# The first stage's small second products and its sum over tokens, computed from high and low parts on stacked partitions

**Profiler page.** One profiled execution on the slowest core, in us unless ns is written; L12 is line 12 of the kernel. 1 busy time (PEld: TensorE's weight loads), 2 busy tenths in 40 slices (PEclk: granted clock), 3 DMA queues, 4 the chain that ended last, 5 costly groups with the idle time before them and its releaser, 6 DMA issues. The chain is left out here.

```text
span 2087.9 us, 34006 instructions; the slowest of 8 cores (2060.3 to 2087.9 us)
## 1 busy us (share of the span) xinstructions
PE 1828.3 (88%) x13668; PEld 1320.7 (63%) x13668; DVE 1118.9 (54%) x1973; ACT 773.7 (37%) x1346; POOL 449.6 (22%) x315
## 2 busy tenths in 40 slices
PE   5999999999596899999999999898888599589688
PEld 3555666555253677777777777787776355366544
DVE  5666665566574655565665556645514442245442
ACT  3444444333441343344444344422202232345331
POOL 1111111101161433223322323313301022100010
PEclk8999888889798999999999999998855799699889
DMA  5433333356744322333232223425323720442141
GB/s 162 140 144 121 122 112 122 122 171 211 235 152 112 102 72 72 82 73 83 74 90 72 72 72 73 101 67 142 102 76 116 224 79 21 138 145 71 60 137 35
DMA packets 171816, 228.48 MB, mean 109 GB/s; under 512 B 56086, under 2 KB 96822, under 8 KB 171660
## 3 DMA queue, kind: packets, MB, share of 16 engines
q1 hardware_dynamic: 171660, 226.30, 35.8%
HBM read 164.38 MB, written 61.88 MB: 108 GB/s over the span
## 5 line engine op out<-in xcount | busy, mean ns | idle before, releaser
L1469 ACT CAST a_tu<-a_pm 128x512 f16<-128x512 f32 x198 | 116.7, 589 | 333.0 <-PE a_pu L1294 333.0
L1604 DVE TENSOR_TENSOR a_sc<-a_psc,masks 128x512 f32<-128x512 f32 x136 | 92.4, 690 | 176.9 <-PE a_psc L1254 170.1
L566 POOL TENSOR_TENSOR a_rn<-a_ss,a_minus_half 128x8 f32<-128x8 f32 x34 | 82.7, 2432 | 443.5 <-DVE a_ss L628 443.5
L702 PE MATMUL a_pk<-a_wk,a_mix_high 128*128 128x512 f32 x272 | 167.1, 614 | 9.5 <-DVE a_mix_low L592 9.5
L1548 POOL TENSOR_TENSOR a_sc<-a_sc,masks 128x512 f32<-128x512 f32 x68 | 99.3, 1460 | 326.7 <-DVE a_sc L1604 326.7
L1643 DVE TENSOR_TENSOR a_mp<-a_pm,masks 128x512 f16<-128x512 f32 x198 | 129.4, 681 | 40.9 <-PE a_pm L1282 40.8
L1292 PE MATMUL a_pm<-a_tu,a_mp 128*128 128x64 f16 x1584 | 121.3, 194 | 17.1 <-DVE a_mp L1643 16.0
L1292 PEld LDWEIGHTS a_pm<-a_tu,a_mp 128*128 128x128 f16 x1584 | 108.1, 99 | 29.6 <-DVE a_mp L1643 28.2
L1294 PE MATMUL a_pu<-a_mp,a_tu 128*128 128x64 f16 x1584 | 120.8, 194 | 0.0
L1469 ACT CAST a_tu<-a_pu 128x512 f16<-128x512 f32 x198 | 118.4, 598 | 0.0
L1400 PE MATMUL a_pch<-wv,a_mix_high 128*128 128x512 f32 x208 | 107.9, 519 | 7.6 <-issue 7.0
(11 more groups left out here) (339 smaller groups left out, 4979.4 us busy)
## 6 DMA issues: line engine op xcount, KB each, us to landing
factors<-a_stage SPq DMA_DIRECT2D x110, 256.0 KB, 2.4
a_wr<-in_a_w_in SPq DMA_DIRECT2D x8, 2048.0 KB, 9.7
a_xs<-in_x_tiles SPq DMA_DIRECT2D x21, 516.0 KB, 4.2
tok_b<-a_bh SPq DMA_DIRECT2D x34, 256.0 KB, 2.1
tok_k<-a_kh SPq DMA_DIRECT2D x34, 256.0 KB, 2.6
a_fac_a<-factors SPq DMA_DIRECT2D x17, 512.0 KB, 4.1
a_bd_b<-factors SPq DMA_DIRECT2D x34, 256.0 KB, 4.6
a_fac_k<-factors SPq DMA_DIRECT2D x17, 512.0 KB, 6.3
```

The costliest lines, as they stand in the source:

```text
L702: nc.tensor.matmul(out, high[:, j, :], w_high[:, j, cols], start=(j == 0), stop=False)
L1469: last = nc.scalar.copy(half_cols(tu[t % 2][:, group[g], i, :], b, i), src)
L1604: nc.vector.tensor_tensor(sc[:, 0:2 + t % 2:1 + t % 2, 2 * j:2 * j + 2, :], psc[j % 2][:, :].rearrange("p (i e c) -> p i e c", i=2, e=2), ...
```

**Old kernel.**

| what | value |
|---|---|
| time, median of 3 runs | 2082.39 us (2078.99 to 2082.83) |
| the profiled execution, its own time | 2089.73 us |
| its span, slowest core (core 4) | 2087.9 us |
| spans of the 8 cores | 2060.3 to 2087.9 us |
| mean granted TensorE clock of the cores | 0.906 to 0.928 |
| TensorE busy over the span | 1828.3 us (88%) |
| VectorE busy | 1118.9 us (54%) |
| ScalarE busy | 773.7 us (37%) |
| matmuls `pzw`, `pza`, `pincl`, 68 records each | 38.9, 38.7, 37.8 us busy |
| first stage | from 0 to about 530 us |

**Reference program.**

```python
dx = xprev - x
xr, xw, xk, xv, xa, xg = (x + dx * mu[j] for j in range(6))
r = xr @ w_in[0]
k = xk @ w_in[1]
w_log = -softplus(-(w0 + tanh(xw @ w_w1) @ w_w2)) - 0.5     # rank 64 in the middle
decay = exp(-exp(w_log))                                     # its logs are summed over the tokens of a chunk
a = sigmoid(a0 + (xa @ w_a1) @ w_a2)                         # rank 64 in the middle
kk = k * k_k;  kk = kk / max(norm(kk per head), 1e-12)
k = k * (1.0 + (a - 1.0) * k_a)
...
```

**Modification.** The operands of `pzw` and `pza` are split into a high part (FP22, which TensorE takes in a single pass) and the remainder. For the left side `hid_parts` holds the high part on partitions 0 to 63 and the remainder on 64 to 127, against the weight's high part in both halves; a second matmul of 97 partitions takes `hid_high` with the weight's low part and with both parts of the bias. The sum over tokens takes `tw_high` and `tw_low` in two matmuls against the mask in FP22. ScalarE makes the high parts (`hid_parts`, `hid_high`, `tw_high`), VectorE the remainders (`hid_low`, `tw_low`). `ks` is a single buffer, `tw_high` and `tw_low` lie in the room of `sq` and `lx`, and `rk` in that of `sq`. At the start the weights come in through `bh` and `kh`, in 12 loads in place of 4, and are cut there.

```diff
...
         wk, wk_low = weight_parts(nc, "a1_wk", arena)
         wa1, wa1_mu = sb("wa1", [P, NB, 2 * RANK]), sb("wa1_mu", [P, NB, 2 * RANK])
-        w2, a2 = sb("w2", [RANK + 1, D]), sb("a2", [RANK + 1, D])
+
+        typed = lambda name, shape, dtype: ctx.enter_context(nc.sbuf_tensor("a1_" + name, shape, dtype))
+        second = [[typed(f"{n}_{part}", [P, D], FP22) for part in ("high", "low")] for n in ("w2", "a2")]
         par = sb("par", [P, 3, D])
...
             low = nc.alloc_sbuf_tensor_at(f"a1_mix_low{i}", [P, NB, P], FP22, offset=place)
             high, rough = (ctx.enter_context(nc.sbuf_tensor(f"a1_{n}{i}", [P, NB, P], dt)) for n, dt in (("mix_high", FP22), ("mix_rough", BF16)))
             parts.append((high, low, rough))
-        hid_w, hid_a = sb("hid_w", [RANK + 1, P]), sb("hid_a", [RANK + 1, P])
+        hidden = sb("hidden", [RANK, 2, P])
+        hid_parts, hid_high = typed("hid_parts", [P, 2, P], FP22), typed("hid_high", [P, 2, P], FP22)
         twice = lambda name, n=HALF: [sb(f"{name}{i}", [P, n]) for i in range(2)]
-        ta, ks, em, ee = (twice(n) for n in ("ta", "ks", "em", "ee"))
+        ta, em, ee = (twice(n) for n in ("ta", "em", "ee"))
+        ks = sb("ks", [P, HALF])
         at, bh, kh, rt = (twice(n) for n in ("at", "bh", "kh", "rt"))
         bonus = twice("bonus", HH)
...
         minus_half = sb("minus_half", [P, 1])
         tw = twice("tw")
-        lx, ep, kku, sq, am, kp, rk = (sb(n, [P, HALF]) for n in ("lx", "ep", "kku", "sq", "am", "kp", "rk"))
+        ep, kku, am, kp = (sb(n, [P, HALF]) for n in ("ep", "kku", "am", "kp"))
+        place = nc.sbuf_base
+        sq, lx = sb("sq", [P, HALF]), sb("lx", [P, HALF])
+        rk = sq
+        tw_high, tw_low = (nc.alloc_sbuf_tensor_at("a1_" + n, [P, HALF], FP22, offset=place + 4 * HALF * i) for i, n in enumerate(("tw_high", "tw_low")))
         kkn = am
...
         pout = [bank(f"pout{i}") for i in range(2)]
         rpar_loaded = sem("rpar_loaded")
+        second_loaded = sem("second_loaded")
         par_loaded, r_loaded, small_loaded = sem("par_loaded"), sem("r_loaded"), sem("small_loaded")
         x_loaded = [sem(f"x_loaded{i}") for i in range(2)]
+        bias_zeroed, second_high, second_low_ready, second_ready = (sem("second_" + n) for n in ("zeroed", "high", "low", "both"))
+        hidden_ready, hid_high_ready, hid_low_ready = sem("hidden_ready"), sem("hid_high_ready"), sem("hid_low_ready")
+        tw_high_ready, tw_low_ready, cum_ready = sem("tw_high_ready"), sem("tw_low_ready"), sem("cum_ready")
         ones_ready, wmu_ready, dx_ready = sem("ones_ready"), sem("wmu_ready"), sem("dx_ready")
...
         bk_stored, bonus_stored = ([sem(f"{n}_stored{i}") for i in range(2)] for n in ("bk", "bonus"))
         ends_stored = [sem(f"ends_stored{i}") for i in range(2)]
-        cum_masks = sb("cum_masks", [P, 2, P])
+        cum_masks = stage[0][:, 0:2, :]
         for i, name in enumerate(("cum_incl", "s_cum_incl")):
             m.extra[name] = cum_masks[:, i, :]
+        cum = typed("cum", [P, 2, P], FP22)
         mask_order, masks_ready = sem("mask_order"), sem("masks_ready")
         TILES = T + 1
+        BIAS_ROWS = (RANK, 96)
         UNITS = 2 * TILES
...
             load_x(0)
             for i, name in enumerate(("a_w_w1", "a_w_a1")):
                 sp.dma_start(wa1[:, :, i * RANK:(i + 1) * RANK], blocks(io[name][0])).then_inc(small_loaded, 16)
-            sp.dma_start(w2[0:RANK, :], io["a_w_w2"][0]).then_inc(small_loaded, 16)
-            sp.dma_start(w2[RANK:RANK + 1, :], io["a_w0"]).then_inc(small_loaded, 16)
             sp.dma_start(bias[:, :, :], io["sum_bias"]).then_inc(small_loaded, 16)
-            sp.dma_start(a2[0:RANK, :], io["a_w_a2"][0]).then_inc(small_loaded, 16)
-            sp.dma_start(a2[RANK:RANK + 1, :], io["a_a0"]).then_inc(small_loaded, 16)
+            sp.wait_ge(bias_zeroed, 1)
+            for room, weight, row in ((bh, "a_w_w2", "a_w0"), (kh, "a_w_a2", "a_a0")):
+                for h in range(2):
+                    sp.dma_start(room[h][0:RANK, :], io[weight][0][:, halves[h]]).then_inc(second_loaded, 16)
+                    for at_row in BIAS_ROWS:
+                        sp.dma_start(room[h][at_row:at_row + 1, :], io[row][:, halves[h]]).then_inc(second_loaded, 16)
             cuts.load(sp, 0)
...
                 pe.wait_ge(dx_ready, t + 1)
                 if t == 0:
-                    pe.wait_ge(small_loaded, 16 * 8)
+                    pe.wait_ge(small_loaded, 16 * 4)
                 wait(pe, low_taken, t)
...
                     last = nc.tensor.matmul(plow[:, 0:P], wa1_mu[:, j, :], dT[t % 2][:, j, :], start=False, stop=(j == NB - 1))
                 last.then_inc(low_filled, 1)
+            def product_of_parts(out, i, cols):
+                (high, low), rows_used = second[i], slice(0, BIAS_ROWS[1] + 1)
+                nc.tensor.matmul(out[:, :], hid_parts[:, i, :], high[:, cols], start=True, stop=False)
+                return nc.tensor.matmul(out[:, :], hid_high[rows_used, i, :], low[rows_used, cols], start=False, stop=True)
+
             def second_low(u):
-                pe.wait_ge(low_taken, u // 2 + 1)
-                wait(pe, tw_ready, u)
-                nc.tensor.matmul(pzw[:, :], hid_w[:, :], w2[:, halves[u % 2]], start=True, stop=True).then_inc(zw_filled, 1)
+                pe.wait_ge(hid_high_ready, 2 * (u // 2) + 2)
+                pe.wait_ge(hid_low_ready, u // 2 + 1)
+                if u == 0:
+                    pe.wait_ge(ones_ready, 2)
+                    pe.wait_ge(second_ready, 4)
+                wait(pe, tw_high_ready, u)
+                product_of_parts(pzw, 0, halves[u % 2]).then_inc(zw_filled, 1)
                 wait(pe, ta_ready, u)
-                nc.tensor.matmul(pza[:, :], hid_a[:, :], a2[:, halves[u % 2]], start=True, stop=True).then_inc(za_filled, 1)
+                product_of_parts(pza, 1, halves[u % 2]).then_inc(za_filled, 1)
             def turn_out(t, h, g):
...
                 wait(pe, ks_ready, u)
                 gemm_of_parts(nc, pk[:, :], parts[t % 2], (wk, wk_low), halves[h],
                               before=(lambda j: cuts.wait_for_block(pe, h, j)) if t == 0 else None).then_inc(k_filled, 1)
-                pe.wait_ge(tw_ready, u + 1)
+                pe.wait_ge(tw_high_ready, u + 1)
+                pe.wait_ge(tw_low_ready, u + 1)
                 if u == 0:
-                    pe.wait_ge(masks_ready, 1)
+                    pe.wait_ge(cum_ready, 1)
                 wait(pe, lx_ready, u)
                 wait(pe, em_ready, u)
                 wait(pe, ep_ready, full_units(t, h))
-                nc.tensor.matmul(pincl[:, :], cum_masks[:, int(t == T), :], tw[u % 2][:, :], start=True, stop=True).then_inc(li_filled, 1)
+                nc.tensor.matmul(pincl[:, :], cum[:, int(t == T), :], tw_high[:, :], start=True, stop=False)
+                nc.tensor.matmul(pincl[:, :], cum[:, int(t == T), :], tw_low[:, :], start=False, stop=True).then_inc(li_filled, 1)
                 prev = (t - 1, 1) if h == 0 else (t, 0)
...
                 act.wait_ge(low_filled, t + 1)
                 wait(act, za_filled, t * 2)
-                if t == 0:
-                    act.wait_ge(ones_ready, 2)
-                nc.scalar.activation(hid_w[0:RANK, :], plow[0:RANK, 0:P], ACT.Tanh)
-                nc.scalar.copy(hid_a[0:RANK, :], plow[RANK:2 * RANK, 0:P]).then_inc(low_taken, 1)
+                nc.scalar.activation(hidden[:, 0, :], plow[0:RANK, 0:P], ACT.Tanh).then_inc(hidden_ready, 1)
+                nc.scalar.copy(hidden[:, 1, :], plow[RANK:2 * RANK, 0:P]).then_inc(low_taken, 1)
+                act.wait_ge(hidden_ready, t + 1)
+                act.wait_ge(low_taken, t + 1)
+                nc.scalar.copy(hid_parts[0:RANK, :, :], hidden[:, :, :]).then_inc(hid_high_ready, 1)
+                nc.scalar.copy(hid_high[0:RANK, :, :], hidden[:, :, :]).then_inc(hid_high_ready, 1)
             def take_second(u):
...
                 wait(act, lx_ready, u - 1)
                 nc.scalar.activation(tw[u % 2][:, :], pzw[:, :], ACT.Tanh, scale=0.5).then_inc(tw_ready, 1)
+                wait(act, ss_ready, u)
+                if u > 0 and full((u - 1) // 2):
+                    act.wait_ge(bonus_ready, full_units((u - 1) // 2, (u - 1) % 2) + 1)
+                nc.scalar.activation(tw_high[:, :], pzw[:, :], ACT.Tanh, scale=0.5).then_inc(tw_high_ready, 1)
                 act.wait_ge(za_filled, u + 1)
...
                 if h == 1 and t < T:
                     take_hidden(t + 1)
                 act.wait_ge(k_filled, u + 1)
-                wait(act, kp_ready, u - 1)
-                nc.scalar.copy(ks[h][:, :], pk[:, :]).then_inc(ks_ready, 1)
+                wait(act, kp_ready, u)
+                nc.scalar.copy(ks[:, :], pk[:, :]).then_inc(ks_ready, 1)
                 act.wait_ge(li_filled, u + 1)
...
```

(48 more changed lines are left out.)

**After the run.** Slower: a run takes 1.6% more time than it did.

| | before | after |
|---|---|---|
| time, median | 2080.69 us (4 runs) | 2114.58 us (4 runs) |
| ratio, 95% interval | | 1.0155 [1.0128, 1.0182] |
| profiled execution: span, slowest core | 2087.9 us | 2107.8 us (core 5) |
| TensorE busy | 1828.3 us | 1780.9 us |
| VectorE busy | 1118.9 us | 1159.1 us |

The kernel is 34 us slower, although TensorE was busy 47 us less. Part of the 47 us is the lower clock of core 4, the slowest before (mean 0.908): the six cores whose clock did not stay down before were busy for 1789 to 1807 us, all eight after for 1769 to 1784 us.

What follows compares the result with a forecast made beforehand. TensorE looked like the limit, but most units hung on a loop through VectorE. `hid_low` +4, units with `pr` -10 and the start +7 made +1 us; with 7 us off for the clock, 2076 us, between 2056 and 2092.

Steps and rivals of the forecast that it cites:

- Three products fall from 1.05 to about 0.54 us each: TensorE's three changed products per unit: fewer passes save 1.5 us per unit, 52 us over 34 units.
- In the 26 plain units this only lengthens the wait: Between key product and VectorE's release in plain units: the TensorE time saved only lengthens its wait.
- The clock rises if TensorE idles more, minus 7 us: Stretch of about 200 us: more TensorE idle may keep the clock up, worth up to 20 us, 7 counted.
- costs the chain 0.3 us once a tile: VectorE's chain: the added `hid_low` operation lengthens it by an estimated 0.3 us a tile, 4 us over 13 tiles.
- In the last four tiles 8 times 1.5 us less 2 count: The 8 units with `pr`, where VectorE waits for TensorE: 12 us saved, less about 2 for `tw_high`, -10 us.
- The wait of `tw_high` for the bonus: In the units with `pr`: `tw_high` now waits for the bonus, taking about 2 us off the saving.
- The start costs 7 us: Kernel start: ScalarE cuts and copies small weights in some twelve steps before `mix_high`, after eight more loads, about +7 us.
- a way to a slower time, 2089 us: Clock unchanged, start costing 10 us or more, chain growing 0.5 us a tile; slower by over 0.2% had chance 0.23.

**Why the prediction was wrong.**

The forecast was 2076 us, between 2056 and 2092, most likely faster; measured was 2114.58 us, 1.55% slower and outside that range. **Main cause:** in the 13 plain tiles of the first stage (those without the `pr` product) TensorE waits for VectorE. The passes saved became idle time (1.75 us in place of 1.11 us ahead of the first small products), and behind the longer idle TensorE was granted 1.2 in place of 2.4 GHz for some three microseconds in every tile. That cost 1.5 us a tile. With four unused matmuls put into the idle of each unit the clock stood at 1.00 from 220 to 300 us, the 13 tiles took 335 to 338 us in place of 355 to 357, and the changed kernel took 2096.02 us, ratio to before 1.0088 in place of 1.0155. Besides the clock, a new VectorE operation in the chain cost 0.6 us a tile and the start about 8 us.

- *Three products fall from 1.05 to about 0.54 us each.* Right in kind, too large for most cores: the 1.05 us was read on a core at clock 0.81. On a core at 1.00 the sum over tokens fell from 0.86 to 0.65 us from start to start. TensorE's busy time on the profiled cores fell from 1828.3 to 1780.9 us, by 47.4 us, where 52 were forecast; but the core before ran at the lower clock. From the six cores before that did not, to the eight after, the mean fell by about 21 us only, with matmuls lengthened by the low clock in every tile after. The Trainium skill says, in "FP8 and Floating Point Precision", section "TensorE Precision Notes", that true FP32 takes four passes through the array; the rows before, 0.27 us for a single pass and 1.05 us for the float32 product, agree.
- *In the 26 plain units this only lengthens the wait.* Right, and half of the story: a longer wait was taken to cost nothing.
- *The clock rises if TensorE idles more, minus 7 us.* This is the step that failed, with its sign. I had read two windows before, 36.65 of 40 us busy at 1.00 and 39.18 of 40 at 0.81, both of core 4, as cause and effect. Before the fall all eight cores were busy for 36.65 or 36.66 of 40 us, and only two of them fell to 0.81; the other six stayed at 36.65 or 36.66 us. A lower clock makes the same matmuls last longer, so the busy share followed the clock. And on those six cores, at 0.96 to 1.00, there was next to no clock to be gained. On core 0 TensorE was busy 65.84 of 80 us at 0.94 after the change, 72.20 of 80 at 1.00 before. The kernel before, with nothing but one 0.6 us VectorE operation more in the chain of each plain unit, took 2123.11 us, ratio 1.0206: 18 or 19 of its 26 plain units grew by 2.2 us, the others by 0.6, and the clock there fell to 0.94 as well. The Trainium skill says in "TensorE: Matmul & The Clock Gate", Part 1, that an idle or cold TensorE runs at 1.2 GHz and a busy one at 2.4 GHz, and that activity releases the throttle. The windows of this change agree: 0.53 and 0.62 right behind the idle, 1.00 four microseconds after its end; the 0.81 of two cores before is neither of the two. By that rule the first group of 16 small matmuls would up to double behind an idle; it took 3.68 in place of 2.05 us.
- *`hid_low`, the VectorE operation that makes the low part of the small hidden products, costs the chain 0.3 us once a tile.* The mechanism was right, the size too small: it is 0.42 us long and the operations on either side of it now start 1.17 us apart, in place of 0.6, so it costs 0.6 us a tile, 8 us in 13. It also held back `pzw`, 1.17 us of idle, which I had not seen; with the operation moved that idle was gone. Made before the copy of `ks`, the 13 plain tiles took 342.3 to 344.9 us in place of 355.2 to 357.1, and the last four about 7 us less, part of it from a clock that fell less often. In the whole time, 2108.05 us, ratio 1.0145, this does not stand out from the change, ratio 1.0155 [1.0128, 1.0182].
- *In the last four tiles 8 times 1.5 us less 2 count.* Missed: 10 us less were forecast; they took 129.7 to 135.9 us, against 127.5 to 132.9 before on the six cores whose clock stood at 0.99 or 1.00, some 3 us more. With `hid_low` moved ahead of the copy of `ks` they took 123.1 to 127.9 us, so its place ate most of the saving, part of it by the clock (0.97 to 0.99 in these tiles after the change, 1.00 with the move). The wait of `tw_high` for the bonus ate about 3 us (127.4 to 131.9 us without that wait), where 2 were forecast; the total time did not show this (ratio 1.0152).
- *The start costs 7 us.* Right: the first copy of `ks` came 4.7 to 14.2 us later, 8 us in the mean. With the key weight's loads put ahead of the small ones, and the first tile's parts made before the small weights are cut, about 5 us came back in the trace.

The forecast also named a way to a slower time, 2089 us; it had the start and the chain in it and no loss of clock. With the unused matmuls and the early `hid_low` together, the changed kernel came to ratio 0.9994 [0.9968, 1.0019], with plain tiles of 328 to 330 us in place of 355 to 357 after the change and 332 to 334 before it. So the clock and the chain account for the loss in the plain tiles; the start, still about 8 us later, is then balanced by shorter plain and last tiles.

Open: why TensorE loses the clock in the first unit on cores 0, 3, 4 and 5 and in the second on 1, 2, 6 and 7 (with `rk` laid into the room of `ks`, which leaves the plain tiles as they are, all eight lost it in the first unit, so it is not bound to the core), and why cores 4 and 5 alone ran at 0.81 in the profiled run before.

**What to carry to other kernels.**

Before taking work off an engine, ask what ends its waits: if it is another engine's chain, the work saved turns into idle time and is worth nothing. On TensorE it can be worth less than nothing, since the matmuls behind a longer idle can run at half the clock; look at the granted clock in windows of two microseconds behind each wait, and if a wait cannot be shortened, matmuls that nobody reads may pay (here they took the ratio from 1.0155 to 1.0088). Read the clock on every core, not on the slowest alone: only two of eight were at 0.81 here. And place each new small operation where its engine idles, not where its result is wanted: the same 0.42 us cost 0.6 us a tile inside the chain, and ahead of it the units whose clock stood took 10.8 us, as before the change.

**What the runs showed of the hardware that I had not expected.**

- Idle times of 1.75 us, far shorter than the work between them, can cost the clock, and each time the price is the same: 1.5 to 1.6 us in the unit. With waits of 1.11 us the clock stood in all but two or three of 13 tiles on six cores; with waits of 1.72 us in the kernel before, 18 or 19 of 26 units lost 1.6 us.
- The length of the wait does not settle it. A wait of 1.74 us was followed by 2.05 us for a group, one of 1.75 us by 3.05 us. With `hid_low` early both waits of a tile were 1.74 or 1.75 us and the clock fell 9 or 10 times in 26 units; with waits of 1.72 us in the kernel before, whose units are longer, it fell in 18 or 19. What decides between them is not shown.
- Which unit of a tile loses the clock differs between cores that run the same instructions, and after the change it stays the same from the second tile on.
- Four 128x512 matmuls put into the idle cost nothing that could be measured in the unit: 14.4 us with and without them where the clock stood.
